# Weights asked for first, the input behind two of them, and one engine's program written out

**Profiler page.** How to read it: one execution, slowest core, us unless ns; L and a number is a source line. 1 busy time by engine, 2 the same in 40 slices (tenths; PEclk the granted TensorE clock), 3 DMA queues, 4 the chain that set the end, 5 groups by cost and what they waited for, 6 DMA issues and landing times.

```text
span 4818.6 us, 66189 instructions
## 1 busy us (share of the span) xinstructions
PE 4090.1 (85%) x23702; PEld 3568.7 (74%) x23702; DVE 3532.0 (73%) x6335; ACT 1396.2 (29%) x1995; POOL 1803.9 (37%) x1075
## 2 busy tenths in 40 slices
PE   6889999833599999999888999997337999999996
PEld 4866889632489888989767678885226998889885
DVE  2407323899899999999942272259998999999998
ACT  3227211221323332333232361112113332323331
POOL 1200000000188777887621000000002777778774
PEclk9999999977899999999979899998779999999998
DMA  5220112313499999999843101122226999999996
GB/s 211 108 102 1 53 63 100 114 35 114 137 397 402 389 392 370 403 391 394 334 184 139 60 1 62 62 100 105 70 79 217 404 397 384 397 373 405 392 396 252
DMA packets 328018, 1083.16 MB, mean 225 GB/s; under 512 B 25632, under 2 KB 123984, under 8 KB 276112
## 3 DMA queue, kind: packets, MB, share of 16 engines
q0 software_dynamic: 151168, 552.73, 29.5%
q1 hardware_dynamic: 76688, 472.42, 24.9%
q10 hardware_dynamic: 99968, 55.58, 3.8%
HBM read 1021.11 MB, written 59.51 MB: 224 GB/s over the span
## 4 chain that ended last, share of the span: by engine, by line
DVE 33%; PE 33%; POOL 11%; DVEq 8%; issue 8%; DMA 4%; ACT 2%; ACTq 0%; SPq 0%
PE PS L578 7%; PE PS L587 6%; PE PS L588 6%; PE PS L589 6%; POOL got_a L553 6%; DVE acc L1869 6%; POOL got_b L553 6%; DVE ring_lo L1839 4%; DVE ohB L1820 3%; DMA ring<-weights 3%; DVEq L1861 3%; DVE spare L1869 3%; DVEq L1846 2%; PE PS L582 2%; PE PS L750 2%
## 5 line engine op out<-in xcount | busy, mean ns | idle before, releaser
L553 POOL DMA_INDIRECT got_a<-u_rows,sidx x256 | 432.7, 1690 | 1265.8 <-DMA gate_matrix<-stg 1167.5
L1289 ACT CAST ring_hi<-ring 128x2048 fp32r<-128x2048 f32 x256 | 489.6, 1913 | 1270.7 <-DMA ring<-weights 1270.7
L587 PE MATMUL PS<-hT_hi,ring_hi 128*128 128x384 f32 x2048 | 688.8, 336 | 14.5 <-DVE ring_lo L1839 14.5
L589 PE MATMUL PS<-hT_hi,ring_lo 128*128 128x384 f32 x2048 | 688.3, 336 | 0.0
L588 PE MATMUL PS<-hT_lo,ring_hi 128*128 128x384 f32 x2048 | 687.5, 336 | 0.0
L587 PE MATMUL PS<-ring_hi,W_hi 128*128 128x512 f32 x1536 | 607.7, 396 | 54.6 <-DVE W_lo L1855 54.5
L589 PE MATMUL PS<-ring_hi,W_lo 128*128 128x512 f32 x1536 | 604.7, 394 | 0.0
L588 PE MATMUL PS<-ring_lo,W_hi 128*128 128x512 f32 x1536 | 604.3, 393 | 0.0
L1839 DVE TENSOR_TENSOR ring_lo<-ring,ring_hi 128x2048 fp32r<-128x2048 f32 x256 | 585.2, 2286 | 0.0
L553 POOL DMA_INDIRECT got_b<-u_rows,sidx x256 | 434.8, 1698 | 145.3 <-issue 67.4
L553 POOL DMA_INDIRECT got_b<-v_rows,sidx x256 | 428.9, 1676 | 156.4 <-DVE acc L1869 90.2
(11 more groups left out here) (279 smaller groups left out, 8365.2 us busy)
## 6 DMA issues: line engine op xcount, KB each, us to landing
ring<-weights SPq DMA_DIRECT2D x400, 1024.0 KB, 7.8
G<-gate_matrix SPq DMA_DIRECT2D x128, 384.0 KB, 8.9
gate_matrix<-stg ACTq DMA_DIRECT2D x10, 4096.0 KB, 15.9
gate_matrix<-stg ACTq DMA_DIRECT2D x2, 3584.0 KB, 17.0
x_wait<-x POOLq DMA_DIRECT2D x2, 2560.0 KB, 22.6
x<-x_wait ACTq DMA_DIRECT2D x10, 512.0 KB, 11.4
lnr<-lnrows POOLq DMA_DIRECT2D x4, 1024.0 KB, 4.7
got_a<-u_rows,sidx POOLq DMA_INDIRECT x256, 9.0
```

Of the source, the lines that this page charges most:

```text
L553: pool.indirect_dma_start(out=got[n % GB], out_offset=None, in_=u_rows[:, :] if phase % 2 == 0 else v_rows[:, :], in_offset=bass.IndirectO ...
L587: mm(out, a_hi, b_hi, start=first, stop=False)
L589: return mm(out, a_lo, b_hi, start=False, stop=final)
L1289: nc.scalar.copy(ring_hi[s][:, :], ring[:, s, :]).then_inc(hi_ready, 1)
```

**Old kernel.**

| what | value |
| --- | --- |
| time, median of 3 runs | 4820.16 us |
| profiled execution, its own time | 4820.7 us |
| its span | 4818.6 us |
| TensorE (PE) busy | 4090.1 us, 85% |
| VectorE (DVE) busy | 3532.0 us, 73% |
| GpSimd (POOL) busy | 1803.9 us, 37% |
| ScalarE (ACT) busy | 1396.2 us, 29% |
| chain that ended last, shares by engine | DVE 33%, PE 33%, POOL 11%, DVEq 8%, issue 8%, DMA 4%, ACT 2% |

**Task.**

```python
def trunk_layer(x, mod, lp, rope, ctx_kv):
    sh1, sc1, g1, sh2, sc2, g2 = jnp.split(mod, 6, axis=-1)   # mod = silu(c) @ w_mod + b_mod
    h = layer_norm(x) * (1.0 + sc1) + sh1
    mix, own_kv = token_mixer(h, lp, rope, ctx_kv)   # w_in projection, two attentions, 2-D Fourier
    x = layer_norm(DEEPNORM_ALPHA * x + g1 * mix, lp['ln_g'][0], lp['ln_b'][0])
    h = layer_norm(x) * (1.0 + sc2) + sh2
    x = layer_norm(DEEPNORM_ALPHA * x + g2 * peer_ffn(h, lp), lp['ln_g'][1], lp['ln_b'][1])
    return x, own_kv
```

**Modification.** GpSimd asks for the conditioning and the constants first, and for the input only after slot 1 of the weights has landed; the input has a semaphore of its own. VectorE gives the ring free before it waits for the setup. In the first layer the input isn't copied to DRAM: the later load reads `x_in` itself, and ScalarE doesn't wait for the copy. ScalarE's loop over the layers becomes Python's, so that its program holds both layers one after the other.

```diff
--- before.py
+++ after.py
@@ -299,6 +299,7 @@
 
         slot_full = [sem(f"slot_full{i}") for i in range(RING)]
         setup = sem("setup")
+        x_here = sem("x_here")
         ring_free = sem("ring_free")
         layer_free = sem("layer_free")
         params = sem("params")
@@ -510,9 +511,10 @@
 
         @block.gpsimd
         def _(pool):
+            pool.dma_start(cnd[:, :, :], cond.rearrange("p (k s) -> p k s", s=2)).then_inc(setup, 16)
             pool.dma_start(const[:, :], consts).then_inc(setup, 16)
-            pool.dma_start(x[:, :, :], x_in.rearrange("t p d -> p t d")).then_inc(setup, 16)
-            pool.dma_start(cnd[:, :, :], cond.rearrange("p (k s) -> p k s", s=2)).then_inc(setup, 16)
+            pool.wait_ge(slot_full[1], 16)
+            pool.dma_start(x[:, :, :], x_in.rearrange("t p d -> p t d")).then_inc(x_here, 16)
             for l in range(LAYERS):
                 def one(ap):
                     return ap[l:l + 1]
@@ -522,7 +524,8 @@
                 pool.dma_start(ckb[:, :], one(cache_k).rearrange("o p n -> (o p) n")).then_inc(params, 16)
                 pool.dma_start(V[:, 5, :], one(cache_v).rearrange("o p n -> (o p) n")).then_inc(params, 16)
 
-                pool.dma_start(one(x_wait).rearrange("o t p d -> p (o t) d"), x[:, :, :]).then_inc(x_away, 16)
+                if l:
+                    pool.dma_start(x_wait.rearrange("t p d -> p t d"), x[:, :, :]).then_inc(x_away, 16)
 
                 for k in range(N_IN):
                     p = POSITION[IN_SLOT[k]]
@@ -561,7 +564,7 @@
                         pool.wait_ge(sidx_ready, layer_at(l, NS, phase // 2 + 1))
                     for k in range(P):
                         gather(phase, k)
-                pool.wait_ge(setup, 48)
+                pool.wait_ge(setup, 32)
                 pool.wait_ge(v_full, layer_at(l, NB, NB))
                 pool.dma_start(lnr2[:, :, :], lnrows[l * 2 + 1:l * 2 + 2].rearrange("o a n -> (o a n)")
                                .partition_broadcast(P)).then_inc(ln2_rows, 16)
@@ -1033,13 +1036,13 @@
         @block.scalar
         def _(act):
             A = nc.scalar.activation
-            act.wait_ge(setup, 48)
+            act.wait_ge(setup, 32)
             act.wait_ge(cond_clear, 1)
             A(cnds[:, :, 0:2], cnd[:, :, :], ACT.Silu).then_inc(cond_ready, 1)
             used = lamw[:, 11:12]
             nc.scalar.copy(used, const[:, 0:1]).then_inc(tile_expanded, 1)
 
-            with act.Fori(0, LAYERS) as l:
+            for l in range(LAYERS):
                 def root(k, n, n0=0):
 
                     act.wait_ge(var_ready, layer_at(l, N_STD, k + 1))
@@ -1085,7 +1088,8 @@
                 modulate(0, range(NT))
 
                 act.drain()
-                act.wait_ge(x_away, 16 * (l + 1))
+                if l:
+                    act.wait_ge(x_away, 16)
                 for t in range(NT):
                     nc.scalar.copy(h_hi[:, :, t * P:t * P + P], hT[:, :, t * P:t * P + P]).then_inc(h_hi_ready, 1)
 
@@ -1246,7 +1250,7 @@
                     if j >= 17:
                         merged_hi(j - 17)
                 for t in range(NT):
-                    act.dma_start(x_mix[:, t, :], x_wait[bass.ds(l, 1), t].rearrange("o p d -> p (o d)")).then_inc(x_back[t], 16)
+                    act.dma_start(x_mix[:, t, :], x_wait[t] if l else x_in[t]).then_inc(x_back[t], 16)
                 merged_hi(7)
                 for g in (14, 15):
                     act.wait_ge(out_full, layer_at(l, N_OUT, 5 * (g - 13)))
@@ -1401,11 +1405,11 @@
             stt = nc.vector.scalar_tensor_tensor
             reduce = nc.vector.tensor_reduce
             nc.vector.memset(cnds[:, :, :], 0.0).then_inc(cond_clear, 1)
-            dve.wait_ge(setup, 48)
-
             for _ in range(2):
                 nc.vector.memset(lamw[:, 10:11], 0.0).then_inc(ring_free, 1)
                 dve.drain()
+            dve.wait_ge(setup, 32)
+
             copy(lamw[:, 8:10], const[:, 0:2]).then_inc(layer_free, 1)
             dve.drain()
             nc.vector.memset(lamw[:, 10:11], 0.0).then_inc(acc_taken, 1)
@@ -1454,6 +1458,7 @@
                     return last
 
 
+                dve.wait_ge(x_here, 16)
                 statistics(x)
                 inverse_root(0)
                 for t in range(2):
@@ -2030,7 +2035,7 @@
         ("y", (NT, P, D)), ("new_dk", (LAYERS, P, 512)), ("new_dv", (LAYERS, P, 512)),
         ("new_gk", (LAYERS, P, P)), ("new_gv", (LAYERS, P, P)))}
     gate_matrix = dram("gate_matrix", (NB, P, 2 * TD), "Internal")
-    x_wait = dram("x_wait", (LAYERS, NT, P, D), "Internal")
+    x_wait = dram("x_wait", (NT, P, D), "Internal")
     trunk(nc, **ins, **outs, gate_matrix=gate_matrix, x_wait=x_wait)
 
 
```

**Estimate beforehand.** The prediction took the first 56 us to be bound by transfers. A gain of 14 us from the earlier weights plus 1 us from ScalarE's program gave 4805 us, 8 times in 10 between 4798 and 4811 us.

**After the run.** The edit hardly moved the run time (-0.2%).

The kernel after takes 4811.70 us, the median of 20 runs (4804.88 to 4818.06), against 4821.69 us for 20 runs of the kernel before (4814.78 to 4827.48). The ratio is 0.998 with a 95% interval of 0.9974 to 0.9987: 10.0 us faster, 0.2%.

A forecast was written before the change was run, and what follows sets the result against it.

The forecast's parts named there:

- the head: First 56 us, up to the norm's square root: weights start near 1.6 us, eighth slot at 33 to 35 us, 13 to 15 us earlier.
- the term for ScalarE's program: ScalarE, 2% of the chain that ended last: writing its program out removes register work, a gain of 0 to 3 us.
- The input as the next limit: Before the first square root (about 42 us): input lands by 30 us, statistics end by 37 us, so no new limit.
- The way to the other side: ScalarE's longer program is fetched at many points, stalling 20 us or more on the path: 4827 us; no separate chance given.

**Why the prediction was wrong.**

The forecast was 4805 us, 4798 to 4811 us at the edges; the kernel after takes 4811.7 us. Forecast was a gain of 15 us from the 4820.16 us known for the kernel before; measured was a gain of 10.0 us from 4821.69 us, the median of 20 runs. So 1.5 us of the distance is the starting value, and 5 us are the gain. The direction and the head's mechanism held; the term for ScalarE's program had the wrong sign, and the head's was a little too large.

**The main cause of the measured gain** is that the weights are asked for 13.3 us earlier, at 1.37 us in place of 14.69 us, and that the stage up to the norm's square root runs as before from there: 55.69 us became 42.34 us. With the copy of the input to DRAM put back into the changed kernel the root still runs at 42.45 us, the first product of the input projection comes 10.3 us earlier than before, and the whole is 9.5 us faster, so the new order of the requests gives nearly all of the gain without the omitted copy.

**The head, estimated at 13 to 15 us and summed as 14: right in mechanism, 13.35 us measured.** The first request, the full DMA engines and the eighth slot between 33 and 35 us (34.49 us) came as forecast. In the new head the input stands where the copy stood, so from the first request to the eighth slot it is 33.1 us, before 33.2 us. Leaving out the copy under the old order, with ScalarE's program written out, made the head 8.1 us shorter, 1.6 us of it by a setup that landed earlier in that execution, and the kernel 6.9 us faster. That doesn't add to the new order: there the copy, when put back, is asked for only at 30.24 us, once the input has landed, and the eighth slot is used at 34.59 us with it and at 34.49 us without. Leaving it out then gives 3.1 us, at the second slot of the projection.

**The input as the next limit: rightly ruled out.** It landed by 30.4 us, its variance was ready at 37.3 us, and the root waited for ScalarE's copy of the modulation rows, until 41.03 us, and for a table load of 1.28 us.

**The failed step: "I give it 0 to 3 us", as a gain, for ScalarE's program written out.** It lost 3.5 us in the attention of the two layers. The prediction read ScalarE's 2% of the chain as proof that its form hardly matters, and counted the register work that goes away. It didn't ask what becomes of an instruction with two waits once both are on constants. In the attention, where copies of ScalarE stand between the transposes and the products of TensorE, the late wait moved into an instruction of its own, and the copy starts 57 ns after that one: the attention took 1.6 and 1.9 us more in the two layers. With the loop written out and nothing else changed it took 148.1 us in place of 146.5 us; with the two waits in the other order, in the kernel after, 146.0 us. For the whole kernel the loss isn't resolved: with the loop written out alone the total was 2.1 us higher, at a ratio of 1.0003 (0.9994 to 1.0012).

**That 13.35 us less 3.5 us is 9.9 us, beside the 10.0 us between the medians, is luck.** The same sum gives 6.8 us for the kernel with the copy put back (10.3 us at the projection less 3.5 us in its attentions), which measured 9.5 us, and 14.4 us for the one with the waits in the other order, which measured 11.8 us; and single runs of one kernel spread over 13 us. Nor does the profiled run follow the sum. Its lead over the kernel before was 13.4 us at the root, 11.9 us at the start of the first attention, 10.3 us at its end, 8.8 us at the end of the second attention, 10.2 us again at 3640 us, and 3.3 us at the last square root, at 4797.5 us. The last 7 us were lost among the row gathers of the second layer, which the change doesn't touch; over the same stretch the lead (or lag) of the four other changed kernels moved by at most 1.5 us, in both directions. In it TensorE stood at half speed for 48.4 us in the kernel after and for 33 to 36 us in the other five, which may be cause or effect; what took the 7 us stays open.

**The way to the other side, a longer program that must be fetched, at 20 us or more:** nothing of it shows. With the program written out alone the ratio was 1.0003, and the swap of two waits removed the attention's loss at the same length of program.

**What to carry to other kernels.**

Ask for the first transfers before any wait that they don't need: here nearly the whole shift of the request reached the norm's square root, although from the first request to the eighth slot the full engines moved about as many bytes as before. Whatever has slack can go behind them, as the input did here, though that part wasn't tried by itself. A second saving ahead of the same milestone need not add; time what each does alone. When a loop is written out, look at every instruction with two waits: here the wait written first stayed in the copy and the second got an instruction of its own, so the semaphore that comes last should be waited for first. Judge an engine with a small share of the chain by the hand-overs it stands in, since 0.06 us at each came to 3.5 us in the attention here. And follow the gain of a stage further on: most of what the other order of the two waits gained in the attention was gone one stage later.

**What the runs showed of the hardware.**

A granted clock of 1.00 in the rows of the first 83 us of the kernel before isn't a measurement. Stretches of TensorE at the start of the projection, before and then after (busy us and matmuls, granted clock, DMA share, GB/s):

```profile
78.60:83.20 4.60, 4.58 (x21) 1.00 0.02 5
83.30:88.00 4.70, 4.70 (x41) 1.00 0.00 0
```

```profile
65.10:69.70 4.60, 4.52 (x21) 0.52 0.03 5
69.80:74.50 4.70, 4.70 (x42) 1.00 0.00 0
```

Before, the rows say 1.00, that is 2.4 GHz, in both stretches, yet the first has 21 matmuls of the same kind where the second has 41. After, the row says 0.52, near 1.2 GHz, for the same 21. The trace of before has no record of the clock ahead of 83.4 us, and a stretch without a record is shown as 1.00. At 83.4 us the distance from one matmul to the next goes from 0.213 us to 0.118 us, so TensorE ran at half pace up to its first record. The other five traces have their first record at 13.7 to 84.4 us, and in each the pace about doubles there.

In after the first record, full speed, begins at 14.9 us, during the run of four slots at a stretch. From 21.7 us, at the end of a wait of 5.4 us for the fifth slot, the clock stood at half speed for 47.8 us. It looks like a loss of the change, and it cost nothing: up to the projection's start TensorE ran at half pace before as well, and from the square root to the first projection product it is 22.92 us before and 22.84 us after.

Later, stages that keep TensorE busy differ with the time that it stands at half speed in them. From ScalarE's square root at the end of the attention to the one that opens the next norm, twelve stretches in six traces, it is 342.8 to 342.9 us with 6.8 us at half speed, 344.2 to 344.5 us with 10.2 or 13.7 us, and 346.5 to 346.6 us with 20.5 us. The second layer before, after, and with the two waits in the other order:

```profile
2885.90:3230.10 344.20, 330.19 (x1934) 0.98 0.20 75
2877.10:3219.90 342.80, 328.20 (x1934) 0.99 0.20 76
2872.20:3218.70 346.50, 332.49 (x1934) 0.97 0.20 75
```

Only the kernel with the waits in the other order has 20.5 us, in both layers, and there this took back its gain in the attention; whether the swap brings that about or chance does, one trace can't show. The stage from the first projection product to the attention is less clear: 266.7 us before and 267.0 to 269.5 us in the five other kernels in the first layer, where before is the shortest of all (after 268.2), and 267.5 us before and 266.8 to 268.3 us in the second. These differences are as large as the effects under study, so those were read from the attention stage by itself.
